# A two-layer decoder trunk on Trainium2: three projections of the second layer as split products

## The chip, the cores and the metric

The kernel runs on one core of one Trainium2 chip. TensorE multiplies, VectorE and ScalarE work on elements, GpSimd (POOL) does little here, and SyncE (SP) issues nearly all loads. The metric is the device time of one execution in microseconds; less is better. All times are from the profile, from the timed runs, or worked out from them where that is said.

## What is computed

Two layers act on 256 positions of width 1024, in float32. Cut to what matters here:

```python
for i in range(2):
    proj = rms_norm(h, mix_norm_w[i]) @ w_in[i]          # 1024 x 2816
    u, r_q, r_k, r_v, r_g, s_q, s_k, s_v = split(proj)
    y_a = s5_mixer(u, ...)              # complex diagonal scan over the 256 positions
    y_b = retention_mixer(r_q, r_k, r_v, r_g, ...)       # 4 heads; r_q, r_k are rotated first
    y_c = stick_breaking_mixer(s_q, s_k, s_v)            # 8 heads
    h = h + concat(norm(y_a), y_b, norm(y_c)) @ w_out[i]
    h = h + cross_attention(rms_norm(h), mem_n, ...)
    h = h + (swiglu(rms_norm(h)) if i == 0 else moe_swiglu(rms_norm(h)))   # 8 experts, 2 per position
out = rms_norm(h)
```

## The kernel before, in words

One program runs on each engine; the order of its work is written out by hand and semaphores tie the engines together. SyncE streams all weights in blocks of 512 KB through a ring of 12 slots (`ring`, line 676), in the order of `plan_jobs`; it loads into a slot when what the old block in it was for is done (`wait_free`, from line 753).

A plain float32 product takes both operands as they are. `rows_product` (line 882, its matmul is line 893) makes an output with positions on the partitions: for each of four weight blocks, two halves of 128 positions and two pieces of 128 input columns, one product of 512 columns; `cols_product` (line 907) makes the transposed form. A split product works on float32r operands: ScalarE casts an operand to its high part, VectorE subtracts to get the low part, and TensorE adds three products, high by high, high by low and low by high (`product3`, lines 851 to 853). Weights for the output, cross-attention and feed-forward products are split in this way (`attn_w_hi` line 1687 on ScalarE, `attn_w_lo` line 2268 on VectorE), through three pairs of buffers (`attn_pair`: two stages of `w_hi` and `w_lo`, and `h_hi`, `h_lo`).

The part in question is the beginning of layer 2 (l = 1 in the code). TensorE transposes the normed rows to xT, makes the state input u (line 1027), the inputs of the scans (line 1012), queries and keys of the stick-breaking group (line 907), and then in `rows_product` three outputs of 512 columns: `sv` (values), `rqk` (queries and keys of the retention) and `rvg` (its values and gates). Meanwhile VectorE runs the state scan in four groups g, each as `scan_in` (six operations of 512 columns), `scan_run` (four recurrences, line 2225) and `scan_out` (six operations, the last at line 2236); then it rotates `rqk` for each half of the positions (`rotary`). ScalarE moves results out of PSUM (line 1651 and others).

Behind that lie the heads: for four pairs q of stick-breaking heads TensorE makes scores (line 1081), sums (lines 1091, 1092) and outputs (lines 1104, 1107), and between them the retention's scores (lines 1060, 1061) and outputs (lines 1068 to 1070) and the cross-attention's keys (line 907). VectorE makes for each pair `pair_weights` (line 2328) and `pair_fail` (lines 2334, 2337), ScalarE the exponentials and logarithms (lines 1720 to 1727). The state's output needs all four scans (`heads_rest`, line 1121), behind the sums of the last pair.

Of the kernel before, what the change touches and what calls it, by code (L numbers as in the profile page):

```python
# [28 lines left out]
P = 128  # L29
D = 1024  # L30
S = 256
# [356 lines left out]
def trunk(nc, a, out):  # L388
# [6 lines left out]
    with ExitStack() as ctx:  # L395
# [64 lines left out]
        scT = nc.alloc_sbuf_tensor_at("scT", [P, NT * S], F32R, offset=rot_at + 4 * NT * S)  # L460
        mix_hi = nc.alloc_sbuf_tensor_at("mix_hi", [P, KC, S], F32R, offset=zone_s_at + 4 * 1024)
# [13 lines left out]
        def col(name, l, i):  # L475
# [65 lines left out]
                 "attn_w_hi attn_w_lo attn_w_read ident_ready attn_x_hi attn_x_lo mem_hi mem_lo mix_hi_ready mix_lo_ready").split()  # L541
# [40 lines left out]

        release, reads = {}, 0
        for k in jobs:
            name, l = k[0], k[1]
            if name == "in_u":
                release[k] = ("u", l)
            elif name == "in" and k[2] in ("sq", "sk"):
# [26 lines left out]
        def attn_pair(m):  # L615
# [3 lines left out]
            return w_hi[:, STAGES - 2 + m % PAIRS, :], w_lo[:, STAGES - 2 + m % PAIRS, :]  # L619

# [103 lines left out]
        def _(sync):  # L724
# [28 lines left out]
            def wait_free(k):  # L753

                if k in dense_jobs:
                    sync.wait_ge(s["lo_ready"], dense_no(k) // 2 + 1)
                elif k in attn_jobs:
# [62 lines left out]
        def _(pe):  # L820
# [78 lines left out]

            def cols_part(key, i, rhs, name, l, cb, ccs=(0, 1)):  # L900
# [115 lines left out]
            for l in range(DEPTH):  # L1016
# [22 lines left out]
                for name in ("sv", "rqk", "rvg"):  # L1039
                    rows_product([(name, l, t) for t in range(TT)], xT, "in", l, name)  # L1040
# [510 lines left out]
        def _(act):  # L1551
# [90 lines left out]
            for l in range(DEPTH):  # L1642
# [15 lines left out]

                evacuate(("u", l), uT.rearrange("p c s -> p (c s)"))
                if l:  # L1660
                    for i in range(NT):
                        evacuate(("bu", l, i), zone_b[:, i].rearrange("p r s -> p (r s)"))
                    act.wait_ge(s["rot_ready"], 1)
                for i in range(2):
# [29 lines left out]
                if l == 0:  # L1694
# [3 lines left out]
                    for k in range(2):  # L1698
                        nc.scalar.copy(memT_hi[:, 4 * k:4 * k + 4, :], memT[:, 4 * k:4 * k + 4, :]).then_inc(s["mem_hi"], 1)
                for t in range(TT):  # L1700
                    evacuate(("sv", l, t), sv[:, t, :])
                nc.scalar.preload_act_table_set(SILU_SET)
# [308 lines left out]
        def _(dve):  # L2011
# [157 lines left out]
            for l in range(DEPTH):  # L2169
# [38 lines left out]
                def scan_in(g):  # L2208
                    wait_taken(dve, "bu", l, 2 * g)
# [3 lines left out]
                    tt(vtmp, pim, bim, ALU.mult)  # L2213
                    tt(yin[:, 1], pre, bim, ALU.mult)
                    tt(ptmp[:, :, :], pim, bre, ALU.mult)
                    ch.settle()
                    tt(yin[:, 0], yin[:, 0], vtmp, ALU.add)
# [3 lines left out]
                def scan_run(g):  # L2221
                    for r in range(2):
# [4 lines left out]

                def scan_out(g):
                    pre, pim, bre, bim = scan_planes(g)
                    tt(bre, pre, ysc[:, 0], ALU.mult)  # L2230
                    tt(vtmp, pim, ysc[:, 1], ALU.mult)
                    tt(bim, pre, ysc[:, 1], ALU.mult)
                    tt(ptmp[:, :, :], pim, ysc[:, 0], ALU.mult)
                    ch.settle()
                    tt(bre, bre, vtmp, ALU.subtract)
# [14 lines left out]
                for g in range(4 if l else 3):  # L2250
                    scan_in(g)
                    scan_run(g)
                    scan_out(g)
                    if l == 0 and g == 0:
                        state_masks()
                for t in range(TT):
                    rotary(t)
                if l == 0:
# [83 lines left out]
                for q in range(SP + 1):  # L2342
# [14 lines left out]
                    if q == 1:  # L2357
                        key_rows(0)
                    if q == 4:
# [403 lines left out]
```

## Time and profile before

| what | value |
|---|---|
| time, median of 3 runs | 1513.66 us (1513.42 to 1514.73) |
| time of the profiled execution | 1514.0 us |
| its span, first to last instruction | 1512.1 us |
| busy: TensorE, VectorE, ScalarE | 1475.7, 1118.4, 917.3 us |
| mean granted clock of TensorE | 0.994 of full speed |
| mean rate of the loads | 254 GB/s |

The profile counts an engine as busy from the start of an instruction to its end; ends of matmuls are modelled, and their records reach a little over the start of the next. So the pitch, the distance from one start to the next, is the better price of a matmul in a stream. The busy times of stretches tell which engine has no room in a stage; the order of time of an engine tells when each instruction started and, in brackets, how long the engine sat idle before it and what ended that.

### The profile page before, as it was taken

The page shows a single profiled execution, that of the slowest core. Times are in us where ns is not written, and L with a number is a line of the kernel's source. Part 1 is how long each engine was busy: PE and PEld are TensorE (multiplying, and loading weights), DVE is VectorE, ACT ScalarE, POOL GpSimd, SP SyncE. Part 2 cuts the span into 40 slices and gives each one's busy share as a digit, 9 for nine tenths or more (in the row PEclk, how much of TensorE's full clock was granted, in tenths as well). Part 3 has the DMA queues.
Part 4 walks back from the last instruction along what each step waited for, and adds up shares of the span by engine and source line. Part 5 has one row for each costly group of instructions (what it writes and reads, how often), then busy time and mean ns, then how long its engine had stood idle before and what let it go on. Part 6 is the DMA issues. An engine that isn't in the chain of part 4 may idle for free. (4 is left out here: it accounts for less than half of the span.)

```text
span 1512.1 us, 19131 instructions
## 1 busy us (share of the span) xinstructions
PE 1475.7 (98%) x7053; PEld 1200.6 (79%) x7053; DVE 1118.4 (74%) x1129; ACT 917.3 (61%) x1292; POOL 59.9 (4%) x70
## 2 busy tenths in 40 slices
PE   7999999999999999999999999999999999999996
PEld 6658798888878568887788888888888888888885
DVE  4996655555445736545789989889988898888995
ACT  4326465544342036555677777777777787777774
POOL 0000000590000000000000000000000000000000
PEclk9999999999999999999999999999999999999998
DMA  9432644555642515543799998999989999899992
GB/s 310 167 112 98 198 154 146 175 176 188 206 154 84 167 56 168 182 123 99 258 335 381 371 380 309 357 385 364 386 322 351 377 365 383 325 350 380 361 384 78
DMA packets 201676, 384.37 MB, mean 254 GB/s; under 512 B 20458, under 2 KB 62186, under 8 KB 201578
## 3 DMA queue, kind: packets, MB, share of 16 engines
q1 hardware_dynamic: 196998, 382.38, 71.6%
q10 hardware_dynamic: 4580, 0.71, 0.3%
q8 instruction: 59, 0.97, 0.3%
q14 instruction: 39, 0.32, 0.1%
HBM read 381.98 MB, written 1.05 MB: 253 GB/s over the span
## 5 line engine op out<-in xcount | busy, mean ns | idle before, releaser
L2025 DVE TENSOR_TENSOR w_lo<-ring,w_hi 128x2048 fp32r<-128x2048 f32 x264 | 590.4, 2287 | 46.1 <-ACT w_hi L1919 45.6
L1919 ACT CAST w_hi<-ring 128x1024 fp32r<-128x1024 f32 x528 | 513.8, 1054 | 3.3 <-PE ps L853 2.9
L851 PE MATMUL ps<-w_hi,x_hi 128*128 128x512 f32 x880 | 348.7, 396 | 2.0 <-DVE x_lo L2609 1.0
L853 PE MATMUL ps<-w_lo,x_hi 128*128 128x512 f32 x880 | 343.1, 390 | 0.0
L852 PE MATMUL ps<-w_hi,x_lo 128*128 128x512 f32 x880 | 342.4, 389 | 0.0
L851 PEld LDWEIGHTS ps<-w_hi,x_hi 128*128 128x128 f32 x880 | 165.3, 188 | 36.3 <-issue 3.6
L853 PEld LDWEIGHTS ps<-w_lo,x_hi 128*128 128x128 f32 x880 | 165.2, 188 | 35.3
L852 PEld LDWEIGHTS ps<-w_hi,x_lo 128*128 128x128 f32 x880 | 165.5, 188 | 32.4
L851 PE MATMUL ps<-w_hi,h_hi 128*128 128x512 f32 x440 | 171.9, 391 | 0.6 <-ACT zone_s L1958 0.6
L853 PE MATMUL ps<-w_lo,h_hi 128*128 128x512 f32 x440 | 171.5, 390 | 0.0
L852 PE MATMUL ps<-w_hi,h_lo 128*128 128x512 f32 x440 | 171.2, 389 | 0.0
L2469 DVE TENSOR_TENSOR w_lo<-ring,w_hi 128x2048 fp32r<-128x2048 f32 x33 | 80.3, 2434 | 84.7 <-ACT w_hi L1843 84.6
L1898 ACT ACTIVATE zone_s<-ps 128x256 f32<-128x256 f32 x88 | 33.8, 384 | 118.1 <-PE ps L853 118.1
L2268 DVE TENSOR_TENSOR w_lo<-ring,w_hi 128x1024 fp32r<-128x1024 f32 x48 | 58.7, 1223 | 53.3 <-ACT w_hi L1687 53.3
L851 PEld LDWEIGHTS ps<-w_hi,h_hi 128*128 128x128 f32 x440 | 82.6, 188 | 17.5 <-issue 0.6
L853 PEld LDWEIGHTS ps<-w_lo,h_hi 128*128 128x128 f32 x440 | 82.6, 188 | 17.4
L852 PEld LDWEIGHTS ps<-w_hi,h_lo 128*128 128x128 f32 x440 | 82.6, 188 | 16.9
L893 PE MATMUL ps<-ring,xT 128*128 128x512 f32 x192 | 82.7, 592 | 0.0
L1687 ACT CAST w_hi<-ring 128x1024 fp32r<-128x1024 f32 x48 | 50.2, 1046 | 38.6 <-PE ps L853 35.1
L893 PEld LDWEIGHTS ps<-ring,xT 128*128 128x128 f32 x192 | 36.5, 190 | 45.1 <-issue 45.0
L1843 ACT CAST w_hi<-ring 128x1024 fp32r<-128x1024 f32 x66 | 65.1, 1052 | 0.2 <-issue 0.2
L1905 ACT CAST h_hi<-ps 128x256 fp32r<-128x256 f32 x88 | 29.0, 377 | 54.6 <-PE ps L1442 54.6
(346 smaller groups left out, 1938.9 us busy)
## 6 DMA issues: line engine op xcount, KB each, us to landing
ring<-in_w_expert_gu SPq DMA_DIRECT2D x320, 512.0 KB, 6.1
ring<-in_w_expert_down SPq DMA_DIRECT2D x176, 512.0 KB, 6.7
ring<-in_w_in SPq DMA_DIRECT2D x44, 512.0 KB, 4.8
ring<-in_w_dense_gu SPq DMA_DIRECT2D x88, 256.0 KB, 3.2
ring<-in_w_cross_kv SPq DMA_DIRECT2D x32, 512.0 KB, 3.7
ring<-in_w_expert_gu SPq DMA_DIRECT2D x64, 256.0 KB, 5.2
ring<-in_w_dense_down SPq DMA_DIRECT2D x22, 512.0 KB, 5.3
ring<-in_w_out SPq DMA_DIRECT2D x16, 512.0 KB, 3.7
```

The source lines that it names most:

```text
L851: nc.tensor.matmul(dst, x, w, start=first, stop=False, skip_group_check=True)
L852: nc.tensor.matmul(dst, x_rest, w, start=False, stop=False, skip_group_check=True)
L853: return nc.tensor.matmul(dst, x, w_rest, start=False, stop=last, skip_group_check=True)
L893: mm = nc.tensor.matmul(banks[t], lhs[:, kk, t * P:(t + 1) * P], w[:, k, :], start=(kk == 0), stop=(kk == KC - 1))
L1687: nc.scalar.copy(attn_pair(m)[0], slot_of(n)).then_inc(s["attn_w_hi"], 1)
L1843: nc.scalar.copy(w_hi[:, DENSE_STAGE[i % STAGES], :], slot_of(n)).then_inc(s["hi_ready"], 1)
L1898: nc.scalar.activation(sg[:, j % 2], bank(("egu", r, d, j))[:, 0:256], ACT.Silu).then_inc(s["sg_ready"], 1)
L1905: nc.scalar.copy(h_hi[:, j % 2, :, 0:P], bank(("ehT", r, d, j))[:, 0:256].rearrange("p (k s) -> p k s", k=2)).then_inc(s["hT_hi"], 1)
L1919: nc.scalar.copy(w_hi[:, (p * JOBS_P + i) % STAGES_E, :], slot_of(BASE + i)).then_inc(s["hi_ready"], 1)
L2025: v.tensor_tensor(w_lo[:, st:st + 2, :], ring[:, s0:s0 + 2, :], w_hi[:, st:st + 2, :].bitcast(F32), ALU.subtract).then_inc(s["lo_ready"], 1)
L2268: v.tensor_tensor(w_rest, slot_of(job_no[attn_jobs[m]]), w.bitcast(F32), ALU.subtract).then_inc(s["attn_w_lo"], 1)
L2469: v.tensor_tensor(w_lo[:, st:st + 2, :], ring[:, s0:s0 + 2, :], w_hi[:, st:st + 2, :].bitcast(F32), ALU.subtract).then_inc(s["lo_ready"], 1)
```

## The change

In layer 2 the products for `sv`, `rqk` and `rvg` become split products. ScalarE copies xT into a high part `xs_hi` (two casts) and casts the twelve weight blocks (`in_w_hi`); VectorE makes the low part of the input in place (`xs_rest`, as `mix_lo`, which lies where xT does) and the low parts of the weights (`in_w_lo`, line 2337 of the changed file); TensorE runs `split_in_rows`, for each block eight products with the high part of the input and then four with its low part. The three pairs of buffers are those of `attn_pair`. A ring slot is released by its low part. On VectorE only two scans are ahead of the stage: the third runs in pieces between the low parts, and the fourth is begun behind the rotary steps and ended in the heads. Layer 1 keeps its order. The diff, without the lines that only rename:

```diff
+        xs_hi = nc.alloc_sbuf_tensor_at("xs_hi", [P, KC, S], F32R, offset=ckv_at + 4 * 2048)
...
+        in_jobs = [k for k in jobs if k[0] == "in" and k[1] and k[2] in ("sv", "rqk", "rvg")]
...
+                elif k in in_jobs:
+                    sync.wait_ge(s["in_w_lo"], in_jobs.index(k) + 1)
...
+            def split_in_rows(keys, l, cb):
+                banks = [claim(*k) for k in keys]
+                for kq in range(4):
+                    i = in_jobs.index(("in", l, cb, kq))
+                    pe.wait_ge(s["in_w_lo"], i + 1)
+                    w, w_rest = (x.rearrange("p (k n) -> p k n", k=2) for x in attn_pair(i))
+                    if i == 0:
+                        pe.wait_ge(s["xs_hi_ready"], 2)
+                    for t in range(TT):
+                        ts = slice(t * P, (t + 1) * P)
+                        for k in range(2):
+                            x = xs_hi[:, 2 * kq + k, ts]
+                            nc.tensor.matmul(banks[t], x, w[:, k, :], start=(kq == 0 and k == 0), stop=False, skip_group_check=True)
+                            nc.tensor.matmul(banks[t], x, w_rest[:, k, :], start=False, stop=False, skip_group_check=True)
+                    if i < 4:
+                        pe.wait_ge(s["xs_lo_ready"], kq + 1)
+                    for t in range(TT):
+                        ts = slice(t * P, (t + 1) * P)
+                        for k in range(2):
+                            mm = nc.tensor.matmul(banks[t], mix_lo[:, 2 * kq + k, ts], w[:, k, :], start=False,
+                                                  stop=(kq == 3 and k == 1), skip_group_check=True)
+                        if kq == 3:
+                            done(mm, *keys[t])
+                    if kq < 3:
+                        mm.then_inc(s["in_w_read"], 1)
...
                 for name in ("sv", "rqk", "rvg"):
-                    rows_product([(name, l, t) for t in range(TT)], xT, "in", l, name)
+                    if l:
+                        split_in_rows([(name, l, t) for t in range(TT)], l, name)
+                    else:
+                        rows_product([(name, l, t) for t in range(TT)], xT, "in", l, name)
...
+                def in_w_hi(i):
+                    n = job_no[in_jobs[i]]
+                    act.wait_ge(landed[n % SLOTS], landed_at[n])
+                    if i >= PAIRS:
+                        if in_jobs[i - PAIRS][3] == 3:
+                            wait_filled(act, in_jobs[i - PAIRS][2], l, 1)
+                        else:
+                            act.wait_ge(s["in_w_read"], in_reads(i - PAIRS) + 1)
+                    nc.scalar.copy(attn_pair(i)[0], slot_of(n)).then_inc(s["in_w_hi"], 1)
...
+                    for k in range(2):
+                        nc.scalar.copy(xs_hi[:, 4 * k:4 * k + 4, :], xT[:, 4 * k:4 * k + 4, :]).then_inc(s["xs_hi_ready"], 1)
+                    for i in range(PAIRS):
+                        in_w_hi(i)
...
+                def in_w_lo(i):
+                    w, w_rest = attn_pair(i)
+                    dve.wait_ge(s["in_w_hi"], i + 1)
+                    v.tensor_tensor(w_rest, slot_of(job_no[in_jobs[i]]), w.bitcast(F32), ALU.subtract).then_inc(s["in_w_lo"], 1)
...
+                if l:
+                    for g in range(2):
+                        scan_in(g)
+                        scan_run(g)
+                        scan_out(g)
+                    in_w_lo(0)
+                    in_w_lo(1)
+                    in_w_lo(2)
+                    xs_rest()
+                    scan_products(2)
+                    in_w_lo(3)
+                    scan_sums()
+                    in_w_lo(4)
+                    scan_run(2, (0,))
+                    in_w_lo(5)
...
+                    in_w_lo(10)
+                    in_w_lo(11)
+                    rotary(1)
+                    scan_products(3)
+                    scan_sums()
...
+                    if l and q == 0:
+                        scan_run(3)
+                    if l and q == 1:
+                        scan_back(3, (0, 1), v_late)
+                    if l and q == 2:
+                        scan_done(3, v_late)
```

How VectorE's order moves shows at two places. The first is the third scan of layer 2 (`zone_b`, `hs`, `yT` and `ptmp` are the scan's; `ring`, `w_hi`, `w_lo` and `h_lo` the weights'). Before, from its first product:

```order
L2016 TENSOR_TENSOR hs<-rot_tab,zone_b 128x512
L2016 TENSOR_TENSOR yT<-rot_tab,zone_b 128x512
L2016 TENSOR_TENSOR hs<-rot_tab,zone_b 128x512
L2016 TENSOR_TENSOR ptmp<-rot_tab,zone_b 128x512
L2016 TENSOR_TENSOR hs<-hs,yT 128x512
L2016 TENSOR_TENSOR hs<-hs,ptmp 128x512
L2225 SCALAR_TENSOR_TENSOR hs<-sp,hs 128x256 x4
L2016 TENSOR_TENSOR zone_b<-rot_tab,hs 128x2x256
```

With the change, from the same sums on, with four low parts (line 2337) between them:

```order
L2337 TENSOR_TENSOR w_lo<-ring,w_hi 128x1024
L2082 TENSOR_TENSOR hs<-hs,yT 128x512
L2082 TENSOR_TENSOR hs<-hs,ptmp 128x512
L2337 TENSOR_TENSOR w_lo<-ring,w_hi 128x1024
L2297 SCALAR_TENSOR_TENSOR hs<-sp,hs 128x256 x2
L2337 TENSOR_TENSOR h_lo<-ring,h_hi 128x1024
L2297 SCALAR_TENSOR_TENSOR hs<-sp,hs 128x256 x2
L2337 TENSOR_TENSOR w_lo<-ring,w_hi 128x1024
L2082 TENSOR_TENSOR zone_b<-rot_tab,hs 128x2x256
```

What ran in one piece of twelve operations and four recurrences is now cut by a low part after every two operations. The second place is the heads. Before, VectorE between the first and the second pair, and on to the retention's second head pair (`ckv`) and the keys (the copy):

```order
L2282 TENSOR_TENSOR ckv<-ps,consts 128x256
L2284 TENSOR_TENSOR ckv<-ps,consts 128x128
L2328 SCALAR_TENSOR_TENSOR yT<-ps,consts 128x768
```

With the change, the same stretch and on to the second pair's weights (line 2456):

```order
L2410 TENSOR_TENSOR ckv<-ps,consts 128x256
L2412 TENSOR_TENSOR ckv<-ps,consts 128x128
L2297 SCALAR_TENSOR_TENSOR hs<-sp,hs 128x256 x4
L2456 SCALAR_TENSOR_TENSOR yT<-ps,consts 128x768
...
L2451 COPY ckv<-ps 128x512
L2082 TENSOR_TENSOR zone_b<-rot_tab,hs 128x2x256
L2082 TENSOR_TENSOR xT<-rot_tab,hs 128x512
L2082 TENSOR_TENSOR zone_b<-rot_tab,hs 128x2x256
L2082 TENSOR_TENSOR ptmp<-rot_tab,hs 128x512
L2456 SCALAR_TENSOR_TENSOR xT<-ps,consts 128x768
```

The fourth scan's recurrences now stand before the weights of the first pair, and its products back before those of the second; its two sums follow later, before the weights of the third.

## Rows read from the trace of the kernel before

**Rows 1.** Stretches: length; busy PE, PEld, DVE, ACT, POOL; granted clock, DMA share, GB/s.
```profile
498.00:539.00 41.00, 41.00 (x97) 18.14 (x96) 24.23 (x40) 3.80 (x6) 0.00 (x0) 1.00 0.59 192
539.00:577.00 38.00, 37.88 (x241) 29.09 (x241) 21.50 (x31) 20.14 (x27) 0.00 (x0) 1.00 0.17 53
...
700.00:740.00 40.00, 34.03 (x172) 29.05 (x170) 30.29 (x51) 24.95 (x39) 0.00 (x0) 0.87 0.39 135
...
780.00:1500.00 720.00, 719.45 (x3292) 595.42 (x3291) 641.09 (x465) 545.87 (x702) 0.00 (x0) 1.00 0.96 352
```
**Rows 2.** Order of time of TensorE, layer 2: start, length, line, operands, count.
```profile
497.94 41.36 PE L893 MATMUL ps<-ring,xT 128*128 128x512 f32 x96
539.14 1.04 PE L1048 MATMUL ps<-consts,yT 128*128 128x128 f32 x8
```
**Rows 3.** The same: first matmuls of two blocks each, output and cross-attention output.
```profile
602.94 0.39 PE L851 MATMUL ps<-w_hi,mix_hi 128*128 128x512 f32 x1
...
605.74 0.39 PE L851 MATMUL ps<-h_hi,mix_hi 128*128 128x512 f32 x1
...
685.64 0.39 PE L851 MATMUL ps<-w_hi,y_hi 128*128 128x512 f32 x1
...
688.37 0.39 PE L851 MATMUL ps<-w_hi,y_hi 128*128 128x512 f32 x1
```
**Rows 4.** Order of time of ScalarE, layer 2 (in brackets: idle before, and releaser).
```profile
477.48 0.60 ACT L1653 ACTIVATE zone_s<-ps 128x512 f32<-128x512 f32 x1 [4.16 <-PE ps L907]
...
537.63 0.37 ACT L1706 COPY ckv<-ps 128x256 f32<-128x256 f32 x1 [23.86 <-PE ps L893]
...
605.99 1.05 ACT L1687 CAST w_hi<-ring 128x1024 fp32r<-128x1024 f32 x1 [1.75 <-PE ps L853]
```
**Rows 5.** Order of time of VectorE: two low parts of weights in a row.
```profile
628.13 1.22 DVE L2268 TENSOR_TENSOR w_lo<-ring,w_hi 128x1024 fp32r<-128x1024 f32 x1
629.26 1.22 DVE L2268 TENSOR_TENSOR h_lo<-ring,h_hi 128x1024 fp32r<-128x1024 f32 x1
```
**Rows 6.** The same: third scan (two operations, its recurrences), starts of the rotary steps.
```profile
494.79 0.69 DVE L2016 TENSOR_TENSOR hs<-rot_tab,zone_b 128x512 f32<-128x512 f32 x1
495.51 0.69 DVE L2016 TENSOR_TENSOR yT<-rot_tab,zone_b 128x512 f32<-128x512 f32 x1
...
499.28 2.87 DVE L2225 TENSOR_TENSOR_SCAN hs<-sp,hs 128x256 f32<-128x256 f32 x4
...
523.99 0.88 DVE L2016 TENSOR_TENSOR yT<-ps,consts 128x256 f32<-128x256 f32 x2 [5.39 <-PE ps L893]
...
526.95 0.88 DVE L2016 TENSOR_TENSOR yT<-ps,consts 128x256 f32<-128x256 f32 x2
```
**Rows 7.** Load issues of w_in: count, size, median us from issue to landing.
```profile
ring<-in_w_in SPq DMA_DIRECT2D x44, 512.0 KB, 4.8
```
**Rows 8.** Order of time of VectorE in the heads.
```profile
545.24 0.42 DVE L2282 TENSOR_TENSOR ckv<-ps,consts 128x256 f32<-128x256 f32 x1 [15.36 <-PE ps L1061]
...
553.27 0.96 DVE L2328 SCALAR_TENSOR_TENSOR yT<-ps,consts 128x768 f32<-128x768 f32 x1 [2.78 <-PE ps L1092]
...
560.36 0.96 DVE L2328 SCALAR_TENSOR_TENSOR xT<-ps,consts 128x768 f32<-128x768 f32 x1 [2.22 <-PE ps L1092]
...
568.07 0.96 DVE L2328 SCALAR_TENSOR_TENSOR yT<-ps,consts 128x768 f32<-128x768 f32 x1 [0.57 <-PE ps L1092]
...
569.93 0.96 DVE L2337 TENSOR_TENSOR xT<-xT,consts 128x768 f32<-128x768 f32 x1
```
**Rows 9.** TensorE and ScalarE in the heads, each in its order of time.
```profile
555.01 0.70 PE L1060 MATMUL ps<-ckv 64*128 64x256 f32 x2
...
571.42 0.65 PE L1104 MATMUL ps<-yT,zone_s 128*64 128x256 f32 x4
...
572.22 0.91 PE L1091 MATMUL ps<-xT,consts 128*128 128x384 f32 x2
...
569.06 0.84 ACT L1727 ACTIVATE yT<-yT 128x768 f32<-128x768 f32 x1 [0.23 <-DVE yT L2328]
```

More of the change, by code:

```diff
@@ L1699, in _ @@
                         nc.scalar.copy(memT_hi[:, 4 * k:4 * k + 4, :], memT[:, 4 * k:4 * k + 4, :]).then_inc(s["mem_hi"], 1)
+                if l:
+                    for i in range(PAIRS, 7):
+                        in_w_hi(i)
                 for t in range(TT):
                     evacuate(("sv", l, t), sv[:, t, :])
+                if l:
+                    for i in range(7, len(in_jobs)):
+                        in_w_hi(i)
                 nc.scalar.preload_act_table_set(SILU_SET)
@@ L2226, in scan_run, with scan_back, scan_done @@
                     ch.settle()
+                v_late = xT[:, 6:8, :]
                 def scan_out(g):
+                    scan_back(g)
+                    scan_done(g)
+                def scan_back(g, parts=(0, 1), vt=vtmp):
                     pre, pim, bre, bim = scan_planes(g)
[L2230 to L2233, printed above, removed]
+                    if 0 in parts:
+                        tt(bre, pre, ysc[:, 0], ALU.mult)
+                        tt(vt, pim, ysc[:, 1], ALU.mult)
+                    if 1 in parts:
+                        tt(bim, pre, ysc[:, 1], ALU.mult)
+                        tt(ptmp[:, :, :], pim, ysc[:, 0], ALU.mult)
+                def scan_done(g, vt=vtmp):
+                    pre, pim, bre, bim = scan_planes(g)
                     ch.settle()
[L2235 removed]
+                    tt(bre, bre, vt, ALU.subtract)
                     v.tensor_tensor(bim, bim, ptmp[:, :, :], ALU.add).then_inc(s["x_ready"], 1)
@@ new lines, in xs_rest @@
+                def xs_rest():
+                    dve.wait_ge(s["xs_hi_ready"], 2)
+                    for i in range(2):
+                        wait_filled(dve, "sk", l, i)
+                    for kq in range(4):
+                        two_ = slice(2 * kq, 2 * kq + 2)
+                        v.tensor_tensor(mix_lo[:, two_, :], xT[:, two_, :], xs_hi[:, two_, :].bitcast(F32),
+                                        ALU.subtract).then_inc(s["xs_lo_ready"], 1)
+                if l:
+                    for g in range(2):
[12 more added lines that the diff above has]
+                    in_w_lo(5)
+                    scan_run(2, (1,))
+                    in_w_lo(6)
+                    scan_back(2, (0,))
+                    in_w_lo(7)
+                    scan_back(2, (1,))
+                    in_w_lo(8)
+                    scan_done(2)
+                    in_w_lo(9)
+                    rotary(0)
+                    in_w_lo(10)
+                    in_w_lo(11)
+                    rotary(1)
+                    scan_products(3)
+                    scan_sums()
+                else:
+                    for g in range(3):
+                        scan_in(g)
+                        scan_run(g)
+                        scan_out(g)
+                        if g == 0:
+                            state_masks()
+                    for t in range(TT):
+                        rotary(t)
```

31 lines of the change are left out of this document (17 added, 14 removed).

## The prediction

> **What bounds the kernel now.** I read the busy times of the stretches first [rows 1]. From 498 to 539 us, where the second layer makes its values, rotary inputs and gates, TensorE is busy for all 41.00 us at a granted clock of 1.00, while VectorE works 24.23 us of them and ScalarE 3.80. In the heads (539 to 577 us) TensorE is busy 37.88 of 38 us, and in the experts 719.45 of 720. So TensorE paces the second layer from its projections on, apart from the router around 700 to 740 us (34.03 of 40). Nothing there is tied to a fixed time: loads, casts and low parts are all released by what TensorE or VectorE has finished. Time taken out of the 41 us should therefore arrive at the end, unless another engine becomes late on the way.
>
> TensorE's order of time [rows 2] gives the stage to be replaced: 96 records of the plain float32 product at line 893 run from 497.94 to 539.14, when the transposes behind it start. That is **41.20 us** for 48 products of 512 columns (a product leaves two records), 0.858 us each.
>
> **What takes the place of the 48 products.** Each becomes three split products: 144 matmuls of 512 columns. The trace has this form at two pitches. In the output projection a block of 12 starts every 2.80 us (602.94 to 605.74, 0.2333 us each); in the cross-attention's output it is 2.73 us (685.64 to 688.37, 0.2275) [rows 3]. Twelve blocks cost 33.6 us by the first and 32.8 by the second. I take the first: it is nearer, since it reads the same tensor mix_lo for the low parts in the same layer. **33.6 us in place of 41.20: 7.6 us less**; by the other pitch 8.4. Neither row has the new order inside a block (two products in turn on one stationary piece), so both ends stay.
>
> The precision of the pieces has a rule. The Trainium skill (FP8 and Floating Point Precision, section TensorE Precision Notes) says that a true float32 matmul is four passes through the array and that the reduced form is cut to fewer bits on reading; by it three products would cost 3/4 of 41.20, 30.9 us. The rows say 33.6 or 32.8, and the sum goes by them.
>
> **ScalarE gets** two casts of 1024 columns (the high part of the input) and twelve of a weight block each, 14 at 1.05 us [rows 4], 14.7 us in all. The first five, 5.2 us, go where it stood idle 4.16 us ahead of the queries' evacuation (477.48); that comes 1 us later, and the heads read the queries only 60 us behind it. The rest lie in the idle time of the stage, in which ScalarE is busy 3.80 of 41 us and once idle for 23.86 [rows 1, 4]. A cast of block i+3 may start when TensorE has read block i (three buffers), so it ends some 1.3 us after that, a good two block times before the block is wanted. Nothing on the path: 0. If that cover were gone, TensorE would wait for a cast and a low part, 1.05 + 1.22 us, per block.
>
> **VectorE gets** twelve low parts, 1.13 us apart (628.13 to 629.26) [rows 5], and four pieces of the input's low part of 512 columns, at most the 0.72 us of a scan's operation (494.79 to 495.51) [rows 6]: 13.6 + 2.9 = 16.5 us. In exchange the fourth scan leaves its place ahead of the rotary steps: twelve operations and 2.87 us for the recurrences, 11.5 us; the rotary step of one half takes 2.96 (523.99 to 526.95) [rows 6]. I follow the new order by these: three low parts from 494.79 to 498.2; the input's low part waits for and follows the last key product (497.94) and ends by 500.9, its first piece at 498.9; then four scan products, low part 3 done at 504.8; two sums and low part 4 at 507.5; after that one low part every 2.6 us (half a scan 1.45, low part 1.13): numbers 5 to 9 at 510.1, 512.7, 515.3, 517.9, 520.5; rotary of the first half to 523.5; numbers 10 and 11 at 524.6 and 525.8; rotary of the second to 528.8; products and sums of the fourth scan to 533.2. TensorE wants block i at 497.94 + 2.80 i: block 3 at 506.3, 4 at 509.1, 7 at 517.5, 9 at 523.1, 10 at 525.9, 11 at 528.7, and the transposes at 531.5. The smallest margin is 1.3 us (block 10); the mean step of VectorE is shorter than a block. So TensorE does not wait: 0, with rival A as the other side. The fourth scan's products end 4 us before the first head needs VectorE (545.24 in the old time, 537.6 in the new), where it had been idle for 15.36 us [rows 8].
>
> **SyncE** now releases the twelve slots at a low part instead of a read by TensorE. By the times above each low part ends before TensorE reads its block, so the loads behind it start no later. The gate weights still wait for the key product as before; they are issued behind 498 and land in a median 4.8 us [rows 7], some 10 us before the cast of block 8 (about 515). 0 us.
>
> **The heads** take the rest of the fourth scan into VectorE's order: the recurrence (2.87 us) after the first pair, the four products back (2.9) after the second, the two sums (1.5) after the third: 7.3 us. Before the next weights step VectorE was idle 2.78, 2.22 and 0.57 us [rows 8]. The recurrence fills the first gap (2.87 and a hand-over in 2.78, then 553.27): 0.15 late. The products back end at 561.1 where 560.36 was the start: 0.75 late. The sums push the third to 569.7 where 568.07 stood: 1.6 late. On TensorE this shows where its margin is smaller [rows 9]: the third score of the retention (555.01) hangs on VectorE directly, 0.15; the third pair's output (571.42) needs ScalarE's exponential, which ended at 569.9 (569.06 + 0.84) and now ends at 571.5, just in time; the sums of the fourth pair (572.22) need the product that ended at 570.89 (569.93 + 0.96) and now at 572.5, another 0.2. The fourth pair's weights wait for those sums and have nothing inserted ahead of them. **Plus 0.4 us.** Bounds: 0, and 7.3 if none of the gaps could be used.
>
> **The sum.** 41.20 - 33.6 - 0.4 = 7.2 us. The profiled execution took 1514.0 us; its span is 1512.1, with 1.9 around it that the change does not touch. 1514.0 - 7.2 = 1506.8. The median of the runs, 1513.66, lies 0.34 below that execution, so I forecast **1506.5 us**. Own bounds: 1505.3 with the faster pitch and no loss in the heads, 1508 with 1.5 us in the heads and some bubbles at the new waits.
>
> **The rivals.**
> A. *Low parts pace the stage.* TensorE waits at the nine blocks that have one step of VectorE ahead. For: everything on VectorE is in order, so one late cast delays all behind it. Against: 2.6 us a step against 2.80 a block, 1.3 us margin. With 0.4 us at each, 3.6 of the 7.2 us go: 1510.1.
> B. *The heads give all of it back.* If every inserted operation shows on TensorE, 7.3 us: 41.20 - 33.6 - 7.3 = 0.3, 1513.4, no change that can be told. For: TensorE had no idle time there and waits for VectorE at each pair. Against: the gaps of [rows 8].
> C. *Slower: the heads wait and the clock falls.* Place: the same 38 us. In the router, 6 us of idle time and short matmuls go with a granted clock of 0.87 over 40 us [rows 1], between the levels 2.4 and 1.2 GHz. If the heads lost all 7.3 us as idle time and a like share of their clock (0.13 of 38 us, 4.9 us), the sum is +7.3 + 4.9 - 7.6 = 4.6 us: 1518.3. It decides from the point at which VectorE hides nothing; the clock in the heads is 1.00 now, and I see 0.4 us of waits.
> D. *Each split product costs a quarter of a float32 product*, half the 0.429 us of one record at line 893 [rows 2]: 0.2146 us, 30.9 us for the stage, 41.20 - 30.9 - 0.4 = 9.9 us less, 1503.8. Against it stand both pitches of [rows 3]; no row is that short. The rule of the Trainium skill named above (FP8 and Floating Point Precision, TensorE Precision Notes) would have it so.
> E. *The saving is not made*: the stage waits for weights, so that its end stays. Against: DMA share 0.59 in the stage, and 10 us between landing and use. 1513.7.
>
> **How the numbers follow.** Forecast 0.73, A 0.10, B 0.05, C 0.03, D 0.06, E 0.03. The range from the forecast's lower bound, a little widened, to A, 1504.8 to 1510.2, leaves out B to E, 0.17, and keeps the rest. A difference of 0.2% is 3.0 us, about what a measurement of this kernel can tell from none. Forecast, A and D are faster by more: 0.89. B and E are the same: 0.08. C is slower: 0.03.
>
> **What would show it.** Right: from the last key product to the transposes 33 to 34 us instead of 41.20, no idle time of TensorE against a low part there, the pitch of a block 2.73 to 2.80; in the heads less than 1 us more; everything behind earlier by the same amount, the experts unchanged. Wrong: TensorE waiting for line 2337 (the low parts), VectorE waiting for casts between its half scans, a granted clock under 1.00 between 498 and 577 us, or a router that ends no earlier.

## The result, and the profile after

| | time, median of runs (us) | profiled execution | span |
|---|---|---|---|
| before | 1513.54 (1512.24 to 1514.73, 4 runs) | 1514.0 | 1512.1 |
| after | 1503.92 (1501.73 to 1505.48, 4 runs) | 1501.73 | 1499.9 |

The ratio is 0.9935 (95% interval 0.9921 to 0.9949): faster. The time is 2.6 us below the forecast of 1506.5 and 0.9 us below the low end of its range, 1504.8. The profiled execution of after is the shortest of its four, so the two traces lie 12.2 us apart where the medians lie 9.6 apart.

The rows of after that answer to [rows 2, 3, 9], TensorE's order of time:

```profile
457.43 7.14 PE L1064 MATMUL ps<-xT,ring 128*128 128x256 f32 x32 [1.33 <-DVE xT L2107]
...
494.85 0.58 PE L923 MATMUL ps<-w_hi,xs_hi 128*128 128x512 f32 x1
...
497.80 0.39 PE L923 MATMUL ps<-w_hi,xs_hi 128*128 128x512 f32 x1
...
500.51 0.39 PE L923 MATMUL ps<-h_hi,xs_hi 128*128 128x512 f32 x1
...
505.95 0.39 PE L923 MATMUL ps<-w_hi,xs_hi 128*128 128x512 f32 x1
...
522.27 0.39 PE L923 MATMUL ps<-w_hi,xs_hi 128*128 128x512 f32 x1
...
527.72 1.03 PE L1088 MATMUL ps<-consts,yT 128*128 128x128 f32 x8
...
543.68 0.70 PE L1100 MATMUL ps<-ckv 64*128 64x256 f32 x2 [0.22 <-DVE ckv L2412]
...
561.15 0.88 PE L1131 MATMUL ps<-xT,consts 128*128 128x384 f32 x2
...
565.15 0.63 PE L1170 MATMUL ps<-consts,ckv 128*128 128x128 f32 x4
...
566.50 0.39 PE L861 MATMUL ps<-memT_hi,w_hi 128*128 128x256 f32 x1
...
696.08 1.92 PE L1300 MATMUL ps<-wrt,xT 128*128 128x8 f32 x16 [1.35 <-DVE xT L2107]
```

Read it as stations. The stage runs from 494.85 to the transposes at 527.72: **32.87 us, where it was 41.20**; a block takes 2.71 or 2.72 (497.80 to 500.51), 0.2267 per matmul, and only the first takes 2.95. The stretch in front of the stage, from layer 2's first product, is 37.42 where it was 37.61 (460.33 to 497.94 before). From there to the transposes it is 70.29 in place of 78.81: **8.52 us less**. The heads, from 527.72 to 566.50, take 38.78 in place of 38.30 (539.14 to 577.44): **0.48 more**. So the changed part gives 8.04 us. But layer 2 already starts 2.90 us earlier (457.43 against 460.33), ahead of anything that was changed, and the stretch from the heads' end to the first expert product is 1.78 shorter (144.99 against 146.77); the experts to the end are 0.52 longer. -2.90 - 8.52 + 0.48 - 1.78 + 0.52 = -12.2.

The windows of after, the stretches of [rows 1]:

```profile
495.00:528.00 33.00, 33.00 (x148) 27.28 (x148) 31.29 (x46) 12.70 (x14) 0.00 (x0) 1.00 0.75 255
528.00:566.00 38.00, 37.55 (x239) 28.82 (x239) 30.04 (x44) 20.25 (x28) 0.00 (x0) 1.00 0.12 42
689.00:729.00 40.00, 34.06 (x180) 28.91 (x179) 31.48 (x53) 24.95 (x39) 0.00 (x0) 0.91 0.45 156
768.00:1488.00 720.00, 718.88 (x3289) 594.78 (x3287) 641.16 (x466) 545.80 (x703) 0.00 (x0) 1.00 0.96 352
```

In the stage TensorE is busy for all 33 us, and VectorE now for 31.29 of them: both engines are nearly full, so the fit is close. In the heads VectorE's work rose from 21.50 to 30.04. The router's granted clock is 0.91 where it was 0.87, and that is a stretch in which nothing was changed.

VectorE's order of time, to set beside [rows 5, 6, 8]:

```profile
495.34 2.50 DVE L2346 TENSOR_TENSOR mix_lo<-xT,xs_hi 128x512 fp32r<-128x512 f32 x4
...
500.65 1.22 DVE L2337 TENSOR_TENSOR w_lo<-ring,w_hi 128x1024 fp32r<-128x1024 f32 x1
...
503.30 1.23 DVE L2337 TENSOR_TENSOR w_lo<-ring,w_hi 128x1024 fp32r<-128x1024 f32 x1
...
516.40 1.23 DVE L2337 TENSOR_TENSOR w_lo<-ring,w_hi 128x1024 fp32r<-128x1024 f32 x1
...
520.50 1.22 DVE L2337 TENSOR_TENSOR w_lo<-ring,w_hi 128x1024 fp32r<-128x1024 f32 x1
521.64 1.22 DVE L2337 TENSOR_TENSOR h_lo<-ring,h_hi 128x1024 fp32r<-128x1024 f32 x1
...
538.99 2.86 DVE L2297 TENSOR_TENSOR_SCAN hs<-sp,hs 128x256 f32<-128x256 f32 x4
...
546.73 0.68 DVE L2082 TENSOR_TENSOR zone_b<-rot_tab,hs 128x512 f32<-128x512 f32 x1
...
556.26 0.69 DVE L2319 TENSOR_TENSOR zone_b<-zone_b,ptmp 128x512 f32<-128x512 f32 x1
```

Low part 3 starts at 500.65, low part 9 at 516.40: 2.63 us a step, against a block of 2.72. Low part 10 ends at 521.72 and its block starts at 522.27: 0.55 us to spare, the smallest margin. The rows at 538.99, 546.73 and 556.26 are the fourth scan's end in three pieces between the heads.

ScalarE's casts, with what released them in brackets, beside [rows 4]:

```profile
498.05 1.05 ACT L1708 CAST w_hi<-ring 128x1024 fp32r<-128x1024 f32 x1 [2.22 <-PE ps L930]
...
519.81 1.05 ACT L1708 CAST h_hi<-ring 128x1024 fp32r<-128x1024 f32 x1 [1.67 <-PE ps L930]
...
527.46 0.37 ACT L1772 COPY ckv<-ps 128x256 f32<-128x256 f32 x1 [5.30 <-PE ps L930]
```

Each of the nine casts inside the stage waits for TensorE's last read of the block three ahead of it, and ScalarE has idle time in front of every one (0.70 to 2.22 us).

### The profile page after: what moved, and what is told of

It reads as the page before. It is cut to its first block and busy times, and to the rows that moved or that the text cites. A ratio compares the mean times of both kernels' runs of the same rounds, so it can differ in the third digit from the quotient of the medians.

```text
span 1499.9 us, 19271 instructions
## 1 busy us (share of the span) xinstructions
PE 1464.1 (98%) x7101; PEld 1206.4 (80%) x7101; DVE 1134.1 (76%) x1145; ACT 931.8 (62%) x1306; POOL 59.9 (4%) x70
## 5 line engine op out<-in xcount | busy, mean ns | idle before, releaser
L2720 DVE TENSOR_TENSOR zone_s<-zone_s,ps 128x256 f32<-128x256 f32 x88 | 36.6, 421 | 26.2 <-ACT zone_s L1964 26.0
L944 PE MATMUL ps<-xT,ring 128*128 128x256 f32 x256 | 55.9, 379 | 0.0
```

The costliest lines, as they stand in the source:

```text
L944: mm = nc.tensor.matmul(bk[:, cc * 256:cc * 256 + 256], ws[kk // 2][:, kk % 2, m:m + P], rhs[:, kk, :], start=(kk == 0), stop=(kk == KC - 1))
L2720: free(v.tensor_tensor(hh[:, j % 2, 0, :], sg[:, j % 2], bank(("egu", r, d, j))[:, 256:512], ALU.mult), "egu", r, d, j)
```

## The experiments

The open questions were whether the 4 us outside the changed part belong to the change, which of the parts costs and gives what, and why the blocks ran at 2.72 us where the output projection's [rows 3] run at 2.80. No kernel leaves out any of the computation; they differ in order and place, and one in the form of the products.

**The changed kernel again** (no edit).

> The changed kernel, unaltered, for a second trace and more times. In its first pair of traces the stage of the split products went from 41.20 to 32.87 us (-8.33) and the heads behind it from 38.30 to 38.78 (+0.48), which is -7.85; but the spans lie 12.2 us apart, 2.9 of them ahead of layer 2's stage and about 1.6 in the router, where no instruction was changed. Theory V (those parts vary from run to run): this trace shows the stage at 32.9 +- 0.1 and the heads at 38.8 +- 0.1 again, while layer 2's first u product starts anywhere from 457 to 461 us (457.4 in the first trace of the changed kernel, 460.3 before) and the router's 9 to 11 us differ too; times from 1501 to 1507. Theory S (the change also shortens untouched stretches, by code or by transfers that lie otherwise): layer 2's start at 457.4 +- 0.3 and the router at 9.2 +- 0.3 again, times at 1501.7 +- 1.

Measured: 1505.33 us (1501.45 to 1506.25, 5 runs) against 1513.15 (21 runs), ratio 0.9941 (0.9927 to 0.9955). Stage and heads are within 0.01 us of 32.87 and 38.78 again; layer 2 starts at 460.11, the router's second half (from its last 16 short products to the selection) takes 10.77 in place of 9.15. Its rows in the router:

```profile
698.57 3.54 PE L1300 MATMUL ps<-wrt,xT 128*128 128x8 f32 x16 [1.35 <-DVE xT L2107]
701.97 1.63 PE L1366 MATMUL ps<-x_hi 128*128 128x512 f32 x3
```

The product behind the same 16 starts 3.40 us after their first here, and 1.78 in the first trace (696.08 to 697.86). Theory V holds, S falls. All traces in one table (from each trace's order of time on TensorE; "to the transposes" counts from layer 2's start, "router" is its second half as above):

| kernel | layer 2 starts | to the transposes | heads | router | span |
|---|---|---|---|---|---|
| before | 460.33 | 78.81 | 38.30 | 10.75 | 1512.1 |
| before, again | 458.64 | 78.81 | 38.30 | 10.57 | 1510.8 |
| after | 457.43 | 70.29 | 38.78 | 9.15 | 1499.9 |
| after, again | 460.11 | 70.30 | 38.78 | 10.77 | 1504.1 |
| after, third | 460.06 | 70.31 | 39.96 | 9.15 | 1504.1 |
| heads only | 460.60 | 78.81 | 38.78 | 10.74 | 1512.3 |
| fourth scan ahead | 459.72 | 70.29 | 41.21 | 10.54 | 1505.5 |
| low parts apart | 460.39 | 79.87 | 38.78 | 10.76 | 1513.9 |
| scan run ahead | 460.40 | 70.31 | 38.67 | 10.77 | 1504.1 |
| mixed rows moved | 460.77 | 70.30 | 39.95 | 9.14 | 1503.6 |
| both moves | 460.18 | 70.31 | 38.68 | 10.75 | 1503.8 |
| a quarter far | 460.25 | 70.49 | 38.77 | 10.75 | 1504.2 |
| other order | 460.43 | 71.48 | 38.77 | 9.14 | 1503.7 |
| both moves, again | 459.92 | 70.31 | 39.88 | 11.97 | 1505.1 |

**The kernel before again** (no edit) and **the changed kernel a third time**.

> The kernel before, unaltered, for a second trace. Theory V (untouched stretches vary): the plain stage is 41.20 and the heads 38.30 again, layer 2's first u product lies somewhere from 457 to 461 us and the router takes 9.1 or 10.8 us; the two need not be those of the first trace (460.33 and 10.75). Theory S: 460.3 and 10.75 again, since nothing was changed.

> The changed kernel, unaltered, a third time, beside the next one on the same chip. Stage 32.87, heads 38.78 (or up to 1.3 more where the clock falls in them, as in the run with the moved tile), time 1503.5 to 1505.5 in the median; ratio to the kernel before 0.9935 to 0.9950.

Measured: before 1512.64 us (one run), its stage and heads unchanged to the hundredth, layer 2 starting 1.69 us earlier than in its own first trace. After 1505.49 (1504.00 to 1506.83), 0.9943 (0.9930 to 0.9957). The start of layer 2 moves by up to 3.3 us over the fourteen traces and the router by up to 2.8, and in both the values of the two kernels overlap. The fourteen timed runs of the changed kernel together have a median of 1504.99; the 39 of before that ran beside the experiments, 1512.82: 7.83 us apart, where the stations gave 8.04.

Much of what moves these stations is the granted clock. In the router it is 0.79 over the 9.15 us of the first trace after and 0.66 over the 10.77 of the repeat. Layer 1 has a second such place, ahead of its products of 512 columns; the windows of the repeat and of the first trace after, the columns of [rows 1]:

```profile
43.00:48.00 5.00, 5.00 (x18) 4.19 (x18) 4.65 (x5) 2.91 (x6) 0.00 (x0) 0.66 0.19 69
43.00:48.00 5.00, 5.00 (x26) 4.46 (x25) 4.76 (x4) 2.59 (x6) 0.00 (x0) 1.00 0.11 41
```

TensorE is busy all the time in both, behind 32 products with a stationary of 32 rows (line 1049 of the changed file), but 64 products (line 944) take 15.30 us in the repeat and 13.98 in the first trace. Both traces of before, the first after and the one with the fourth scan ahead have no such fall; the ten others do, heads only among them. Two traces of before are too few to say that it has none. The clocks listed with the timed runs speak against a difference: their mean is 0.9929 over the 39 of before and 0.9928 over the 14 of after, and in each kernel the runs of a lower clock are longer (before: 1515.0 on average at 0.991, 1512.5 at 0.994; after: 1506.4 and 1502.9).

The third trace showed something new: heads of 39.96. Its windows in them, the columns of [rows 1], and one row of TensorE:

```profile
545.00:550.00 5.00, 4.78 (x29) 3.54 (x29) 4.76 (x9) 1.09 (x2) 0.00 (x0) 0.80 0.00 0
550.00:555.00 5.00, 5.00 (x28) 3.97 (x25) 3.81 (x6) 3.18 (x4) 0.00 (x0) 0.86 0.00 0
```

```profile
546.33 0.70 PE L1100 MATMUL ps<-ckv 64*128 64x256 f32 x2 [0.22 <-DVE ckv L2412]
...
549.46 1.65 PE L1121 MATMUL ps<-zone_s 64*128 64x256 f32 x8
```

The wait of 0.22 us is the same as in the first trace, but the granted clock then falls to 0.80 and the eight products that take 0.92 elsewhere take 1.65. Three of the eleven traces that have the scan's end, or part of it, between the heads show such a fall (third, mixed rows moved, both moves again), at 1.2 us each, the last of them without the wait of 0.22. Neither trace of before does; two are too few to say whether the change brings it.

**Only the scan's end moved.** The projections are plain again and the first three scans run whole; of the edit, the two places that make the products plain:

```diff
-        in_jobs = [k for k in jobs if k[0] == "in" and k[1] and k[2] in ("sv", "rqk", "rvg")]
+        in_jobs = []
...
-                    if l:
-                        split_in_rows([(name, l, t) for t in range(TT)], l, name)
...
+                    rows_product([(name, l, t) for t in range(TT)], xT, "in", l, name)
```

> The three projections are plain products again and the scans 1 to 3 whole, as before; only the fourth scan's end is left between the heads. Theory V: stage 41.2 us, heads 38.5 to 38.8 us (+0.2 to +0.5 for VectorE's 9.4 us of scan in the heads' gaps), so the time is that of before or up to 0.5 us more: 1513.5 to 1514.0 by the median of before, with whatever spread the start of layer 2 has. Theory S, if it is the moved scan that shortens the untouched stretches: 1509.5 to 1511. Rival B of the prediction (the heads give all back) would show heads of 42 us or more here.

Measured: 1513.99 us against 1513.15, 1.0006 (0.9996 to 1.0015); stage 41.20, heads 38.78. In the trace the moved scan costs 0.48 us in the heads, and the time cannot be told from that of before; the saving is all in the projections.

**The fourth scan finished ahead of the heads.**

```diff
                     scan_products(3)
                     scan_sums()
+                    scan_run(3)
+                    scan_out(3)
...
-                    if l and q == 0:
-                        scan_run(3)
...
```

> The changed kernel, but the fourth scan is brought to its end before the heads. VectorE then has 8 us more (2.9 of scans, 4 products, two sums) behind 530.13 us and comes to the heads' first decay product at about 538 us where it ran at 533.85. Theory: TensorE waits in the heads' first two quarters, 1 to 4 us (the late product is first read at 538.14, and two more decay products with the gated sums queue behind it), the rest of the heads gets its 0.48 us back; time 0.5 to 3.5 us above the changed kernel. If instead the fourth scan's place does not matter (VectorE has 3.7 us of slack ahead of that product), the heads are 38.3 us and the time is 0.5 us below it.

Measured: 1506.80 us (4 runs), 0.9959 (0.9944 to 0.9974), 1.5 above the changed kernel's repeat, though the intervals overlap; heads 41.21. TensorE's first rows after the delay, and the windows there:

```profile
540.86 0.70 PE L1100 MATMUL ps<-ckv 64*128 64x256 f32 x2 [1.21 <-DVE ckv L2414]
...
543.42 1.65 PE L1131 MATMUL ps<-xT,consts 128*128 128x384 f32 x2
...
545.28 1.49 PE L1131 MATMUL ps<-xT,consts 128*128 128x384 f32 x2
```

```profile
540.00:545.00 5.00, 4.14 (x21) 3.08 (x22) 3.15 (x6) 1.38 (x2) 0.00 (x0) 0.83 0.00 0
545.00:550.00 5.00, 4.88 (x24) 3.66 (x23) 2.81 (x5) 1.96 (x3) 0.00 (x0) 0.83 0.00 0
```

One wait of 1.21 us, and behind it the clock at 0.83: the pairs of line 1131 take 1.65 and 1.49 where 0.91 and 0.81 are usual. Against before the heads are 2.91 us longer: 1.28 at the late score and 1.63 in the slower products behind it. Against the change's order, which costs 0.48 itself, they are 2.43 longer. Since falls of 1.2 us come without that wait too, the part of the clock is not shown to be the order's.

**The low parts apart.** The third scan runs whole, then low parts 3 to 8:

```diff
-                    scan_products(2)
-                    in_w_lo(3)
-                    scan_sums()
...
+                    scan_in(2)
+                    scan_run(2)
+                    scan_out(2)
+                    for i in range(3, 9):
+                        in_w_lo(i)
```

> The changed kernel, but VectorE runs the third scan whole (about 10.2 us more in one piece) and only then the low parts 3 to 8. Theory: the alternation is what keeps TensorE fed; without it low part 3 ends about 10 us later than in the changed kernel (503.30 + 1.2 us there; block 3 starts at 505.95), so TensorE waits 6 to 9 us once, at block 3, and then is fed by low parts of 1.2 us each under blocks of 2.72; the stage grows to 39 to 42 us and gives back nearly all that the split products save: 1508 to 1512. Rival (rotary and the later low parts then close up, so that what is lost at block 3 is won back): no, TensorE has no idle time in the stage to win back; it would need blocks shorter than 2.72. If the low parts were not needed that early (theory of slack), the stage stays at 33 us.

Measured: 1515.54 us (10 runs), 1.0017 (1.0007 to 1.0026): slower than before by a little. TensorE's rows, and the windows:

```profile
505.29 1.07 PE L930 MATMUL ps<-h_hi,mix_lo 128*128 128x512 f32 x4
513.94 0.79 PE L923 MATMUL ps<-w_hi,xs_hi 128*128 128x512 f32 x1 [7.59 <-DVE w_lo L2337]
...
514.96 0.63 PE L923 MATMUL ps<-w_hi,xs_hi 128*128 128x512 f32 x1
...
518.47 0.39 PE L923 MATMUL ps<-w_hi,xs_hi 128*128 128x512 f32 x1
```

```profile
506.00:513.00 7.00, 0.35 (x2) 0.00 (x0) 6.50 (x10) 1.04 (x1) 0.00 (x0) 0.84 0.49 182
513.00:520.00 7.00, 6.06 (x19) 4.85 (x20) 3.35 (x4) 1.28 (x2) 0.00 (x0) 0.67 0.62 205
520.00:540.00 20.00, 20.00 (x90) 16.56 (x89) 14.43 (x22) 7.28 (x9) 0.00 (x0) 1.00 0.51 165
```

The wait came at block 3 and was of the size expected, 7.59 us; the block starts 7.75 late. The stage grew by 9.58, to 42.45: the other 1.8 us lie in block 3 itself, which takes 4.53 (513.94 to 518.47) where a block takes 2.72. The clock was granted at 0.84 in the idle stretch and at 0.67 behind it, and the block's first matmuls follow each other at 0.43 us in place of 0.2267. My figure for the time (1508 to 1512) was worked from the first, shortest trace and had no clock in it; from the repeat's 1505.33 the 9.58 gives 1514.9.

**The scan's run ahead of the heads** (the run alone, not the products behind it).

```diff
                     scan_sums()
+                    scan_run(3)
...
-                    if l and q == 0:
-                        scan_run(3)
```

> The changed kernel, but the fourth scan's own run (four scan instructions, 2.9 us) comes ahead of the heads, into the 3.72 us that VectorE idles before the first decay product (530.13 to 533.85 in the first trace after); only the four products and two sums stay between the heads. If the 0.48 us that the heads lost comes from VectorE's late gate sums at the second and third quarters, the heads fall from 38.78 to 38.3 to 38.6 us and the time by 0.1 to 0.4; if VectorE is late anyway by the products (2.9 us at one place), the heads stay at 38.78. If the fourth scan's run ends after the first decay product is due, TensorE waits and the heads grow by up to 0.5. In all cases the stage stays at 32.87.

Measured: 1504.32 us (1503.70 to 1506.13), 0.9949 (0.9936 to 0.9963); heads 38.67, 0.11 less. The wait of 0.22 us ahead of the third score is gone from the trace. So the run, 2.86 us of VectorE, costs 0.11 where the change puts it, and the rest of the 0.48 hangs on the products and sums.

**The mixed rows' high part moved**, alone and with the run ahead (the latter twice).

```diff
-        mix_hi = nc.alloc_sbuf_tensor_at("mix_hi", [P, KC, S], F32R, offset=zone_s_at + 4 * 1024)
+        mix_hi = nc.alloc_sbuf_tensor_at("mix_hi", [P, KC, S], F32R, offset=ckv_at + 4 * 2048)
```

> The changed kernel, with one tile placed elsewhere: the high part of the mixed rows, from which the output projection's 96 products per layer load their stationary, moves from the far end of SBUF's partition (about 188 KB in) to where the new high part of the normed rows lies in layer 2 (about 131 KB). The prediction took 0.2333 us per product from this projection; the new stage ran at 0.2267. Theory address (a stationary at the far end costs 3% of the pitch): the output projection falls from 22.7 to 22.1 us in each layer, its block from 2.80 to 2.72, the time by 0.6 to 1.3 us. Theory order (hi, lo, hi alternating per product costs it, where the new stage takes all high products first): it stays at 2.80 per block, time unchanged within 0.3.

> Both of these moves at once on the changed kernel. If each does what it may at best, 1 to 1.7 us below the changed kernel (about 1503.5 by the repeat's 1505.3); if neither does, its time.

> The changed kernel with the fourth scan's run ahead of the heads and the output projection's high rows at 131 KB, a second time. By the traces it saves 0.1 in the heads and 0.4 to 0.55 in the output projection of each layer (5.54 to 5.60 us per two blocks becomes 5.44): 0.9 to 1.2 us below the changed kernel, if the medians can show so little; if the saving is taken back by waits for the weights' low parts in that projection (0.36 became 0.42 us), nothing.

The output projection of layer 2 with the tile moved, the first matmuls of two blocks that lie two blocks apart:

```profile
593.66 0.39 PE L861 MATMUL ps<-w_hi,mix_hi 128*128 128x512 f32 x1
...
599.10 0.39 PE L861 MATMUL ps<-h_hi,mix_hi 128*128 128x512 f32 x1
```

The same two in the repeat of the changed kernel:

```profile
591.86 0.40 PE L861 MATMUL ps<-w_hi,mix_hi 128*128 128x512 f32 x1
...
597.40 0.40 PE L861 MATMUL ps<-h_hi,mix_hi 128*128 128x512 f32 x1
```

5.44 in place of 5.54 (5.60 in most traces): the pitch goes to 0.2267 with nothing changed but the place. The times: 1503.49 us (1500.95 to 1505.43), 0.9940 (0.9926 to 0.9953) alone; 1504.28, 0.9945 (0.9932 to 0.9959) and 1504.76, 0.9937 (0.9924 to 0.9951) with both moves. All overlap with the changed kernel's 0.9941 and 0.9943, so no gain can be told in the times. In layer 2 the projection goes from 22.65 to 22.84 down to 22.12 to 22.30; in layer 1 it is 23.35 to 23.92 against the repeats' 23.28 and 23.55, since its third block waits for a low part there and takes 3.6 to 4.3 us, where the repeats show 3.2 and 3.4. So in layer 1 what the matmuls save may be waited for; but unmoved tiles show 3.9 (before) and 3.7 (other order) there too, so that is not shown.

**A quarter of the normed rows at the far end**, the order of products kept (without the casts and low parts that follow the tile).

```diff
+        xs_far = nc.alloc_sbuf_tensor_at("xs_far", [P, 2, S], F32R, offset=zone_s_at + 4 * 3072)
...
-                            x = xs_hi[:, 2 * kq + k, ts]
+                            x = xs_hi[:, 2 * kq + k, ts] if kq else xs_far[:, k, ts]
...
```

> The changed kernel, with the first quarter of the normed rows' high part put at the far end of the partition (about 196 KB in) and the rest left where it was, at 131 KB and more; the order of the products is the same in all blocks. That quarter is the stationary of 8 of 12 products in blocks 0, 4 and 8 of the twelve. Theory address: these three blocks take 2.77 to 2.80 us and the nine others 2.72, the stage 33.0 to 33.1. Theory order: all twelve stay at 2.72.

One run, 1505.99 us. The starts of block 4 (far), 5 and 6 (near):

```profile
508.81 0.40 PE L924 MATMUL ps<-w_hi,xs_far 128*128 128x512 f32 x1
...
511.60 0.40 PE L924 MATMUL ps<-h_hi,xs_hi 128*128 128x512 f32 x1
...
514.33 0.39 PE L924 MATMUL ps<-w_hi,xs_hi 128*128 128x512 f32 x1
```

2.79 and 2.73. Block 8 too takes 2.79 and block 0 2.98 in place of 2.95; the other nine take 2.72 or 2.73, and the stage 33.07. The theory of address holds within one stage.

Tiles that no experiment moved agree. In before, a product of the memory reads its stationary from `memT_hi`, laid out behind the zone that holds the mixed rows' high part (line 455). It has the output projection's order of products, and so has the cross-attention's output, whose `y_hi` lies below the middle (line 454). Two matmuls of the former, 18 products apart:

```profile
617.64 0.40 PE L851 MATMUL ps<-w_hi,memT_hi 128*128 128x512 f32 x1
...
621.84 0.40 PE L851 MATMUL ps<-w_hi,memT_hi 128*128 128x512 f32 x1
```

That is 0.2333 us each, as in the output projection, where `y_hi` gave 0.2275 [rows 3].

**The products in the output projection's order.** In place of the two loops over high and low rows:

```diff
...
+                            mm = product3(banks[t], xs_hi[:, 2 * kq + k, ts], mix_lo[:, 2 * kq + k, ts], w[:, k, :], w_rest[:, k, :],
+                                          kq == 0 and k == 0, kq == 3 and k == 1)
...
```

> The changed kernel, with the products of a block in the order of the output projection: high by high, low by high, high by low for each pair of pieces, in place of all products with the high rows first and the low rows last; the tiles stay where they are. Theory address: the blocks stay at 2.72 us and the stage at 32.9 (up to 0.7 more if block 0 now waits for the first low rows, which end about 0.6 us after block 0 starts). Theory order: blocks of 2.80, stage 33.8.

One run, 1505.49 us. The stage is 32.73 from its first product, 2.73 a block, so the order is not what sets the pitch; but that first product waits 0.98 us for the first low rows, and from layer 2's start to the transposes it is 71.48 in place of 70.30. Taking the high rows first hides those low rows: 1.18 us, which is what the change's order is worth.

## Why the prediction was right in kind and off in size

**The bound and the direction** held. TensorE paces the stretch, is busy 33 of 33 us in the new stage, and what it saves there arrives at the end: 8.04 us by the stations, 7.83 between the medians of all runs.

**The stage's term failed: -7.6 us was forecast, -8.52 measured.** The step at fault is the choice between the pitches 0.2333 and 0.2275. I took the first because the output projection reads the same low rows; what counts is where the stationary of the high rows lies, and the new tile lies where the faster pitch holds. The blocks' 2.72 us makes 32.87 out of 33.6 (0.73 of the miss), and the hand-over from the key products is 0.19 us shorter (37.61 to 37.42). The lower bound that I had kept, 32.8, was the right one; my doubt, the order inside a block, turned out not to set the pitch.

**The range had no term for what varies from run to run.** The mis-sized terms alone would have left the time inside it: 1513.66 - 8.52 + 0.48 = 1505.6, and the repeats gave 1505.33 and 1505.49. Two things that the change does not make took it out. The three runs of before that I started from lay 0.8 us above the median of the 39 later ones (1513.66 against 1512.82), and the first four of the changed kernel lie 1.1 below its fourteen (1503.92 against 1504.99). That is chance as far as the runs show: between its own three traces the changed kernel's start of layer 2 differs by 2.7 us and its router by 1.6, where my range left 1.7 below. Three places make up the start of layer 2: layer 1's first product (17.08 us before, 15.51 after, 15.82 in the repeat), the stretch from there to the products of 512 columns (41.60 us, or 43.2 where the clock falls), and the third block of layer 1's output projection with its wait for a low part (3.91, 2.80 and 3.17). Of all fourteen traces the first after has the earliest first product and the shortest third block; it also has no fall of the clock in layer 1 and a fast router. What decides the clock in a given run stays open.

**VectorE: no wait in the stage** held, with the step forecast at 2.6 us measured at 2.63. Its smallest margin was forecast at 1.3 and is 0.55, at the block named (10): the block starts 0.54 earlier in the stage than forecast, and the low part ends 0.21 later. Rival A did not come about. The low parts set apart made one wait at block 3 in place of its nine, and that cost the whole gain.

**ScalarE and SyncE: nothing** held; TensorE shows no wait for a cast or a load in the stage.

**The heads: +0.4** was forecast, +0.48 measured, and alone in its own experiment too. By its parts: the third score 0.15 forecast, 0.09 measured (543.68 lies 11.33 us ahead of 555.01 where the heads' start lay 11.42 ahead); the sums of the fourth pair 0.2, and 0.19 (561.15 against 572.22, from 11.26 to 11.07); another 0.19 ahead of line 1170 that I had not foreseen. There the transposes (565.15) now start 0.15 us behind the end of VectorE's copy of the keys (line 2451, 564.32 and 0.68 long), which releases them; before, that copy had ended 0.25 ahead of them and TensorE's own work set their start. The copy stands behind the fourth pair's weights, which come 0.61 us later in the heads: ahead of them VectorE had been idle for 0.84 us and is so no more.

**Rival C** did not come about, since the waits stayed small; the half of it that speaks of the clock was seen where a wait was large (7.59 us, 1.8 more by the clock), and three times in the heads with a wait of 0.22 us at most. **Rival D** fell: three matmuls at 0.2267 us are 0.680 against a plain product's 0.858, a ratio of 0.79. By the Trainium skill (FP8 and Floating Point Precision, TensorE Precision Notes) a true float32 product is four passes through the array; if a reduced-form product cost one such pass, the ratio would be 0.75, an estimate from that page. The trace does not agree with this estimate: a reduced-form product takes 0.2267 us, more than a quarter of 0.858. **B** fell with the heads' 0.48 us, **E** with the stage's end, which came earlier.

## What to carry to other kernels

Take the price of a new matmul stage from a stage whose stationary lies in the same place, not from the one that shares its other operand, and keep the second pitch as a bound. Before a small change is weighed, take a second trace of the unchanged kernel and compare stations inside it: here the changed stretch repeats to 0.02 us while the ends of the program differ by microseconds. Treat a spread between such traces as a term of the range. When a second engine must feed TensorE block by block, slip its other work between the pieces in steps shorter than a block: the same work in one piece cost 9.6 us here, 1.8 of them by the clock.

## What the hardware showed that I had not expected

- The place of the stationary tile in SBUF's partition sets the pitch of the 512-column split product: 0.2267 us near the middle, 0.231 to 0.233 at the far end, shown by moving one tile alone and by a stage in which only a quarter of it was moved. At the far end the unmoved projection of layer 2 itself takes 2.77 us a block in four traces and 2.80 in seven. Why the far end is slower, where the border lies and what makes this difference, no run here shows.
- One idle stretch of TensorE of 7.59 us, in an otherwise full stage, went with a granted clock of 0.84 in it and 0.67 behind it, and cost 1.8 us beyond the wait; one of 1.21 us went with 0.83 in the ten microseconds around and behind it. The clock also falls where TensorE hardly waits: in the heads in three of eleven traces, at 1.2 us each, and in layer 1 in ten of fourteen, at 1.65, with TensorE busy 5.00 of 5 us. What decides it stays open.
